# Modulation with the vector stationary inside the normalisation, rows by way of DRAM, an early output weight, a late router, and expert rows added to x by the scatter

## The chip, the cores and the metric

The kernel runs on the 8 cores of one Trainium2 chip. Every core runs the same program on two of the 16 batch elements, with no traffic between cores. The metric is the time of one execution in device microseconds (us), taken on the slowest core; a time is the median of several runs.

## The reference, cut to what matters

```python
mod = silu(c) @ w_mod + b_mod                      # 6 x 1024 columns per batch element
sh_a, sc_a, ga_a, sh_f, sc_f, ga_f = split(mod, 6) # and the same of c_ctx for ctx
h = rms(x, norm_mix) * (1 + sc_a) + sh_a           # 2048 tokens x 1024
...                                                # neighbourhood attention and two-way gated scan of h
x = x + ga_a * (concat(na_out, hg_out) @ w_out)
h = rms(x, norm_ffn) * (1 + sc_f) + sh_f
g, e = h @ w_grp + b_grp, h @ w_exp + b_exp        # router: 4 groups, 4 experts in each
...                                                # best group, its two best experts, a weight for each
x = x + ga_f * sum_over_the_2_experts(weight * ((silu(h @ w1[e]) * (h @ w3[e])) @ w2[e]))
out = rms(x, norm_final)
```

All is float32 in and out; most products inside run in bfloat16.

## The kernel before, in words

The program of a core is written by hand, one function per stage and engine, each waiting on semaphores for named events. Stages, in order: `p0`, then for each batch element b (0 and 1) `p1`, `na`, `hg` and `pc`, then dispatch, `moe` and `fin`. Nearly all stages begin with `enter`, which waits until PE, ACT, DVE and POOL have ended the stage before. Engines work strictly in their written order, and so does each queue of DMA issues (SP's, and POOL's among its own work).

- **p0** (L370 to L432) computes `mod`. SP loads `w_mod` in 12 pieces of 1024x512 (2 MB) into two buffers. PE (L404) makes 32 products for each piece: a 128x128 block of the weights is the stationary operand, the three vectors (two of c, one of c_ctx) are the moving one. `modT` holds the result by column: channel on the partition.
- **p1** (L437 to L498) turns 16 tiles of x and 2 of ctx, 128 tokens each, into `hT` and `hcT`, channel on the partition. Per tile: ACT squares and sums (L456) and takes a root, DVE makes the reciprocal and a diagonal matrix of it (L478), PE multiplies 8 blocks of x with that matrix (L496), which scales and transposes, and ACT (L465, odd tiles) or DVE (L485, even tiles) evict 8 pieces of 128x128 with scale and shift from `modT`.
- **na** and **hg** are attention and scan. They end in `mixT`. The last turn of hg's slot loop, g = 4, finishes the last head alone.
- **pc** (L1397 to L1640) opens by spreading three vectors over all partitions: `rep_dve`/`rep_pe` (L1377 to L1392) build 8 diagonal matrices per vector and multiply them with ones, for `gaA` (ga_a), `Af` and `Bf` (scale and shift of the second norm); a fourth such loop (L1422) makes the router's constant `crep`. SP loads `w_out` (4 MB) only after `enter`; DVE multiplies it by ga_a into `wo` (L1514, L1516). Then a loop over 16 tiles: PE projects (L1430), DVE adds x (L1529), stores go to `x_mixed`, ACT squares, PE transposes the tile (L1437), DVE scales (L1537), POOL shifts into `hx` (L1630). After every fourth tile comes the router: logits by PE (L1445, float32), a transposition (L1450), `route` on DVE (L1557 to L1619: some 40 small dependent operations), in whose midst PE counts ranks by prefix sums (L1456 to L1460), and POOL scatters the four tiles' rows to `h_sorted` (L1641), two scatters for each tile.
- **dispatch** (L1649) works out on DVE which expert each of NBLK = 81 blocks of 128 sorted rows has. `gaF` (ga_f) is spread by `rep_dve`/`rep_pe` here.
- **moe**: 81 steps in three interleaved runs, each with a weight buffer `wx` that is loaded (3 MB) only where the expert changes. Per step: POOL issues the gather of rows (L1713), the gather of weights (L1703) three steps ahead, and the scatter of the result (L1722). PE transposes (L1748), makes the first two products (L1765, L1771) and the third (L1780). ACT makes silu (L1791), DVE the product u (L1827) and the copy of the transposed rows (L1810); ACT (L1803) and DVE (L1834) evict one half each of the 128x1024 result, times the token's weight. The row goes to `y_pairs`, which has two rows for each token, so no two scatters touch the same row, and scatter t waits only for the landing of scatter t-3.
- **fin**: per tile of 128 tokens SP loads 1 MB of `y_pairs` and 0.5 MB of `x_mixed`; DVE adds the pair (L1886) and multiplies by `gaF` (L1888), POOL adds x (L1901), ACT squares and takes the root (L1874 to L1878), DVE scales (L1895), SP stores 0.5 MB.

Of the kernel before, what the change touches and what calls it, by code (L numbers as in the profile page):

```python
# [22 lines left out]
PER_RUN = 27  # L23
NBLK = RUNS * PER_RUN
# [103 lines left out]
def program(known, NB=2):  # L128
# [3 lines left out]
    with ExitStack() as es:  # L132
# [28 lines left out]
        hs_d = nc.dram_tensor("h_sorted", [16 * CAP, ROW], I32).ap()  # L161
        x1_d = nc.dram_tensor("x_mixed", [NB, SEQ, D], F32).ap()
        y_d = nc.dram_tensor("y_pairs", [NB * SEQ * 2, D], F32).ap()
# [16 lines left out]
        WO, GA = sem("wo_loaded", 16), sem("rows_loaded", 16)  # L180
        X1S = [sem("x1_stored%d" % i, 16) for i in range(3)]
# [5 lines left out]
        XF = [sem("x1_loaded%d" % i, 16) for i in range(3)]  # L187
        YF = [sem("y_loaded%d" % i, 16) for i in range(3)]
# [58 lines left out]
        wv = A.take("wv", [128, 8, 512], BF16)  # L247
        Vw = A.take("Vw", [128, 4, 8, 520], BF16)
# [4 lines left out]
        krot = A.take("krot", [128, 4, 1024], BF16)  # L253
        bias = [A.take("bias%d" % i, [128, 24 * 128], F32) for i in range(2)]
# [24 lines left out]
        qe = [[A.take("qe%d%d" % (i, d), [128, SEQ], BF16) for d in range(2)] for i in range(2)]  # L279
# [91 lines left out]
        def p0_sp(sp):  # L371
# [1675 lines left out]
```

## Time and profile before

| | us |
|---|---|
| median of 3 runs | 2708.87 |
| lowest and highest run | 2696.57, 2735.01 |
| profiled execution, its own time | 2724.07 |
| its span, slowest core (core 3) | 2722.5 |

The profiled execution's time is the span of its slowest core and 1.6 us around it. Busy shares of the span: PE 67%, DVE 48%, ACT 36%, POOL 38%. The times of engines are sums over the whole program; what bounds a stage is read from the stage's own window. PEclk is the clock that TensorE was granted: 1.00 stands for 2.4 GHz, 0.50 for 1.2 GHz. DMA share is the mean busy share of the core's 16 DMA engines. "issue" as a releaser means that the engine waited for nothing that the profile shows.

### The profile page before, as it was taken

What the parts mean: (1) busy time and instruction counts of PE and PEld (TensorE: products, weight loads), DVE (VectorE), ACT (ScalarE), POOL (GpSimd) and SP (SyncE); (2) the same over time, 40 slices, a digit from 0 to 9 for tenths busy, and PEclk for the clock granted to TensorE, in tenths of its full rate; (3) what the DMA queues carried; (4) which work ended last, traced back from release to release, by engine and by line L of the source; (5) the groups of instructions that cost most, each with busy time, mean ns of one, the idle gap of its engine ahead of it and who ended that gap; (6) DMA issues with size and microseconds to landing.
All of it is one profiled execution on the core that took longest, in us unless ns stands there. A gap on an engine that the chain in (4) does not pass through costs nothing.

```text
span 2722.5 us, 49745 instructions; the slowest of 8 cores (2660.3 to 2722.5 us)
## 1 busy us (share of the span) xinstructions
PE 1822.5 (67%) x17376; PEld 1302.9 (48%) x17376; DVE 1310.1 (48%) x3197; ACT 982.9 (36%) x1918; POOL 1046.2 (38%) x1155
## 2 busy tenths in 40 slices
PE   7977766766755765767777665772788888887000
PEld 7975344545443325344445454331666666665000
DVE  0003477466575444277456665554333333333656
ACT  0007366555551326356556661330111111111222
POOL 0000455255450441265255551243244444442454
PEclk9999898878776887999877885885899999999555
DMA  6656532286863547632187654445465454434998
GB/s 159 151 128 198 124 108 77 32 105 91 113 94 109 163 132 195 173 106 83 42 111 103 94 86 124 135 152 185 174 232 173 164 183 152 168 116 155 306 332 307
DMA packets 109446, 396.89 MB, mean 146 GB/s; under 512 B 25357, under 2 KB 37901, under 8 KB 97936
## 3 DMA queue, kind: packets, MB, share of 16 engines
q0 software_dynamic: 44208, 191.24, 30.8%
q1 hardware_dynamic: 64992, 202.47, 23.7%
q8 instruction: 142, 2.33, 0.4%
q14 instruction: 104, 0.85, 0.1%
HBM read 575.19 MB, written 147.52 MB: 265 GB/s over the span
## 4 chain that ended last, share of the span: by engine, by line
PE 44%; DVE 14%; issue 11%; ACT 10%; DMA 10%; another core or an unknown queue 6%; POOL 2%; SPq 1%; DVEq 1%; ACTq 0%; POOLq 0%
PE ps L877 6%; PE ps L404 6%; PE ps L1430 5%; DMA yf<-y_pairs 4%; PE ps L1765 4%; PE ps L1780 3%; PE ps L888 3%; PE ps L1771 3%; PE ps L596 3%; DMA wx<-wexp_bf,widx 2%; PE ps L1445 2%; PE ps L607 1%; DVE sh L761 1%; DMA xst<-x 1%
## 5 line engine op out<-in xcount | busy, mean ns | idle before, releaser
L1791 ACT ACTIVATE sa<-ps 128x512 f32<-128x512 f32 x81 | 48.4, 598 | 487.3 <-PE ps L1771 251.9
L877 PE MATMUL ps<-hT,hgw 128*128 128x512 bf16 x768 | 207.0, 423 | 2.0 <-ACT mixT L738 2.0
L1827 DVE TENSOR_TENSOR uT<-sa,ps 128x256 bf16<-128x256 f32 x162 | 62.6, 419 | 295.4 <-ACT sa L1791 238.5
L1771 PE MATMUL ps<-hTb,wx 128*128 128x128 bf16 x2592 | 174.4, 220 | 41.9 <-issue 40.8
L1722 POOL DMA_INDIRECT y_pairs<-ysb,yidx x81 | 81.6, 1008 | 292.3 <-DVE hTb L1810 124.9
L1771 PEld LDWEIGHTS ps<-hTb,wx 128*128 128x128 bf16 x2592 | 151.2, 98 | 55.5 <-issue 55.2
L1780 PE MATMUL ps<-wx,uT 128*128 128x512 bf16 x648 | 154.9, 381 | 33.9 <-DVE uT L1827 28.7
L404 PE MATMUL ps<-scT,wst 128*128 128x3 f32 x768 | 164.0, 353 | 18.1 <-DMA wst<-w_mod 18.1
L1630 POOL TENSOR_TENSOR hx<-t,Bf 128x1024 bf16<-128x1024 f32 x32 | 75.1, 2352 | 258.7 <-ACT junk L1471 134.4
L1765 PEld LDWEIGHTS ps<-hTb,wx 128*128 128x128 bf16 x2592 | 156.6, 100 | 33.8 <-issue 17.5
L404 PEld LDWEIGHTS ps<-scT,wst 128*128 128x128 f32 x768 | 163.9, 333 | 18.0 <-issue 18.0
L1765 PE MATMUL ps<-hTb,wx 128*128 128x128 bf16 x2592 | 163.8, 223 | 12.1 <-DMA wx<-wexp_bf,widx 9.0
L1312 DVE SCALAR_TENSOR_TENSOR Ws<-Ws,gin,ps 128x128 f32<-128x128 f32 x240 | 83.5, 348 | 174.0 <-PE ps L1115 106.2
L596 PE MATMUL ps<-hT,wqk 128*128 128x512 bf16 x512 | 138.1, 405 | 42.8 <-DVE rec L832 40.5
L710 ACT ACTIVATE Pt<-S 128x384 bf16<-128x384 f32 (+1 forms) x256 | 139.0, 582 | 66.7 <-DVE S L819 65.6
L766 POOL TENSOR_TENSOR sh<-sh,ropeS_s 128x512 f32<-128x512 f32 x64 | 81.4, 1271 | 203.0 <-DVE rec L832 120.8
L819 DVE SCALAR_TENSOR_TENSOR S<-ps,bias 128x384 f32<-128x384 f32 (+1 forms) x256 | 146.9, 616 | 3.7 <-PE ps L641 2.5
L1430 PE MATMUL ps<-wo,mixT 128*128 128x512 bf16 x512 | 132.7, 420 | 19.7 <-DVE wo L1516 19.7
L888 PE MATMUL ps<-hgw,hT 128*128 128x128 bf16 x2048 | 137.0, 230 | 7.7 <-issue 7.3
L1901 POOL TENSOR_TENSOR xf<-xf,ysum 128x1024 f32<-128x1024 f32 x32 | 102.1, 3190 | 103.9 <-DVE ysum L1888 103.9
L888 PEld LDWEIGHTS ps<-hgw,hT 128*128 128x128 bf16 x2048 | 128.7, 104 | 8.4 <-issue 8.3
L993 POOL TENSOR_TENSOR dm<-Bx 128x512 f32<-128x512 f32 x64 | 68.5, 1070 | 150.5 <-DVE Bx L970 150.5
(260 smaller groups left out, 4174.9 us busy)
## 6 DMA issues: line engine op xcount, KB each, us to landing
wexp_bf<-w_exp POOLq DMA_DIRECT2D x16, 3072.0 KB, 28.6
yf<-y_pairs SPq DMA_DIRECT2D x32, 1024.0 KB, 13.7
wst<-w_mod SPq DMA_DIRECT2D x12, 2048.0 KB, 10.7
bias<-biasg SPq DMA_DIRECT2D x16, 1152.0 KB, 5.3
xst<-x SPq DMA_DIRECT2D x32, 512.0 KB
xin<-x SPq DMA_DIRECT2D x32, 512.0 KB
x_mixed<-x SPq DMA_DIRECT2D x32, 512.0 KB
xf<-x_mixed SPq DMA_DIRECT2D x32, 512.0 KB, 10.3
```

The costliest lines, as they stand in the source:

```text
L404: i = pe.e.matmul(pb[:, cc * 8:cc * 8 + 3], wst[j % 2][:, k, cc * 128:(cc + 1) * 128], scT[:, k, :], start=k == 0, stop=k == 7)
L596: i = pe.e.matmul(pb, w[:, k, c0:c0 + 128], hT[:, k, tile * 512:(tile + 1) * 512], start=k == 0, stop=k == 7)
L710: act.e.activation(Pt[hh][:, s % 4, 0:nl * 128], S32[(2 * s + hh) % 4][:, 0:nl * 128], AF.Exp).then_inc(*done(ACT, "exps", b, j, s, hh))
L819: dve.e.scalar_tensor_tensor(S32[u % 4][:, 0:nl * 128], bank(2 * (s % 2) + hh)[:, 0:nl * 128], 0.125, bias[n % 2][:, at:at + nl * 128], AL ...
L877: o = pe.e.matmul(pb, w[:, k, :], hT[:, k, t512(i)], start=k == 0, stop=k == 7)
L888: o = pe.e.matmul(pb[:, ti * 128:(ti + 1) * 128], lhs, w[:, k, :], start=k == 0, stop=k == 7)
L1312: dve.e.scalar_tensor_tensor(Ws[dr][(i + 1) % 4][:], Ws[dr][i % 4][:], gin[h % 2][dr][:, c:c + 1], bank(3)[:, (c % 4) * 128:(c % 4 + 1) * ...
L1430: o = pe.e.matmul(pb[:, nh * 512:(nh + 1) * 512], mixT[:, kc, i * 128:(i + 1) * 128], wo[:, kc, nh * 512:(nh + 1) * 512], start=kc == 0, s ...
L1765: o = pe.e.matmul(bank(t % 2)[:, fc * 128:(fc + 1) * 128], w[:, k * 512 + fc * 128:k * 512 + (fc + 1) * 128], h[:, k, :], start=k == 0, st ...
L1771: o = pe.e.matmul(bank(2 + hf)[:, (fc % 2) * 128:(fc % 2 + 1) * 128], w[:, 4096 + k * 512 + fc * 128:4096 + k * 512 + (fc + 1) * 128], h[: ...
L1780: o = pe.e.matmul(bank(6 + nh), uT[t % 2][:, kc, :], w[:, 8192 + kc * 1024 + nh * 512:8192 + kc * 1024 + (nh + 1) * 512], start=kc == 0, s ...
L1901: pool.e.tensor_tensor(xf[i % 3][:], xf[i % 3][:], ysum[i % 2][:], ALU.add).then_inc(*done(POOL, "x2", i))
```

## The change

Seven edits, in the order of the program.

1. **Modulation.** `mod_pe`: the vectors (128x3) are the stationary operand and a piece of `w_mod` (128x512) the moving one, 8 products for each piece of 512 columns. The row result (3x512) is copied by ACT (`mod_keep`) and turned to columns by 4 transpositions (`mod_turn`). Three weight buffers in place of two. Ten of the 12 pieces are spread over p1 of batch element 0, the last two (ga_f) over p1 of element 1.
2. **Normalisation.** DVE scales the tile of x itself in place (128x1024), PE transposes four tiles into one bank, and ACT and DVE evict pieces of 128x512, with alternate k. x has 8 buffers in place of 4.
3. **Rows by DRAM.** The columns of `modT` and `A_f` are transposed to rows, stored to a small DRAM tensor `mod_rows`, and loaded back spread over 128 partitions: `gaA`, `Af`, `Bf`, `gaF`. All `rep_dve`/`rep_pe` are gone.
4. **Early output weight.** The loads of `gaA` and `w_out` wait for the last gates of hg (`last_gates`), not for its end; the 8 scalings are done within hg's g = 4, four on POOL and four on DVE. The router's constant is made there too, from a broadcast copy of the shift.
5. **Late router.** Logits, transposition, `route`, ranks and `place` (the second half of the old `route`) stand at slots i = 5, 6, 6, 9, 9 after each group of four tiles, with projections between them; the logits and the ranks have banks of their own.
6. **Expert rows added to x.** NBLK is 79. Both halves of a step's result are evicted by DVE, times a row `gar` that holds ga_f times the token's weight, for whichever batch element the token is of (ACT `gar0`, then DVE). The scatter adds into `x_mixed` (`compute_op=ALU.add`), and scatter t waits for the landing of scatter t-1.
7. **fin** loads one tile of `x_mixed` (five buffers), squares, scales and stores it. `y_pairs`, the pair sum, the product with ga_f and POOL's addition are gone.

```diff
+            for k in range(8):
+                i = pe.e.matmul(bank(6 + j % 2)[0:3, :], scT[:, k, :], wst[j % 3][:, k, :], start=k == 0, stop=k == 7)
-                    i = pe.e.matmul(PS[t % 4][:, k * 128:(k + 1) * 128], xst[t % 4][:, k * 128:(k + 1) * 128], Dm1[t % 3][:], start=True, stop=True)
+            dve.e.tensor_scalar(xst[i % 8][:], xst[i % 8][:], rstd[:, i:i + 1], None, ALU.mult).then_inc(*done(DVE, "p1x", b, i))
...
+                    o = pe.e.transpose(bank(key)[:, (i % 4) * 128:(i % 4 + 1) * 128], xst[i % 8][:, k * 128:(k + 1) * 128], ident32[:])
...
+        def row(b, n):
+            return rows_d[b:b + 1, n * D:(n + 1) * D].partition_broadcast(128)
...
+        def last_gates(E, b):
+
+            E.wait_ge(*when(DVE, "qe", b, 3, 1, 3))
+            E.wait_ge(*when(ACT, "gin", b, 3, 1))
+            E.wait_ge(*when(PE, "s0", b, 3, 1))
+            E.wait_ge(*when(DVE, "ohn", b, 2, 0))
...
+                    if g == 4 and s in (6, 8, 10, 12):
+                        wo_scale(pool, POOL, b, s // 2 - 3)
...
+                if i - 2 < NT and i % 4 == 1 and i > 2:
+                    logits(pe, b, (i - 2) // 4)
+                if i - 3 < NT and i % 4 == 2 and i > 3:
+                    by_token(pe, b, (i - 3) // 4)
+                if i - 6 >= 0 and i % 4 == 1 and i > 6:
+                    rank(pe, b, (i - 6) // 4)
...
-            pool.wait_ge(*when(ACT, "ysb", t))
             pool.wait_ge(*when(DVE, "ysb", t))
             pool.wait_ge(*when(DVE, "yidx", t))
-            if t >= 3:
-                pool.wait_ge(*when(YSC[t % 3], t - 3))
+            if t:
+                pool.wait_ge(*when(YSC[(t - 1) % 3], t - 1))
+            pool.e.indirect_dma_start(out=x1_d.rearrange("b s d -> (b s) d"), out_offset=bass.IndirectOffsetOnAxis(ap=yidx[:, i:i + 1], axis=0), in_=ysb[t % 3][:], in_offset=None, bounds_check=pool.bound_y, oob_is_err=False, compute_op=ALU.add).then_inc(*done(YSC[t % 3], t))
...
+                dve.e.scalar_tensor_tensor(gar[t % 2][:], gaF[1][:], gt[t % 2][:, 0:1], gar0[t % 2][:], ALU.mult, ALU.add).then_inc(*done(DVE, "gar", t))
...
+                for nh in range(2):
+                    o = dve.e.tensor_tensor(ysb[t % 3][:, nh * 512:(nh + 1) * 512], bank(6 + nh), gar[t % 2][:, nh * 512:(nh + 1) * 512], ALU.mult)
```

PE at the start of the program, before: all modulation (`wst` is a piece of `w_mod`, `scT` the vectors), then the tiles of x (`xst`).

```order
L404 MATMUL ps<-scT,wst_73 128x3 x32
L404 MATMUL ps<-scT,wst_74 128x3 x32
...
L404 MATMUL ps<-scT,wst_74 128x3 x32
L496 MATMUL ps<-Dm_0_80,xst_75 128x128 x8
L496 MATMUL ps<-Dm_1_81,xst_76 128x128 x8
```

The same place now (`mrow` is the row result of one piece).

```order
L450 MATMUL ps<-wst_94,scT 3x512 x8
L450 MATMUL ps<-wst_95,scT 3x512 x8
L462 MATMUL ps<-ident_45,mrow_83 128x3 x4
L450 MATMUL ps<-wst_96,scT 3x512 x8
L462 MATMUL ps<-ident_45,mrow_84 128x3 x4
L450 MATMUL ps<-wst_94,scT 3x512 x8
L462 MATMUL ps<-ident_45,mrow_83 128x3 x4
L462 MATMUL ps<-ident_45,mrow_84 128x3 x4
L558 MATMUL ps<-ident_45,xst_74 128x128
```

Four pieces now stand ahead of the first transposition of x, in place of 12, and a piece is 8 products in place of 32.

POOL in moe, one step before: rows (`hrow`), weights (`wx`), result (`ysb`). In brackets are the semaphores that are waited for.

```order
L1713 DMA hrow_230<-h_sorted,hidx 128x516
L1703 DMA wx_227<-wexp_bf,widx 128x12288
L1722 DMA y_pairs<-ysb_239,yidx 8192x1024
```

One step now.

```order
L1913 DMA hrow2_234<-h_sorted,hidx_256 128x516 [waits h_gathered2]
L1903 DMA wx2_231<-wexp_bf,widx_257 128x12288 [waits pe_done,expert_loaded2]
L1921 DMA x_mixed<-ysb2_243,yidx_258 4096x1024 [waits dve_done,y_scattered1]
L1913 DMA hrow0_232<-h_sorted,hidx_256 128x516 [waits h_gathered0]
```

The scatter from buffer 2 waits for the landing of the one from buffer 1, the step before; the next step's gathers stand behind it.

DVE in moe, one step before (`uT` is the product u, `hTb` the transposed rows).

```order
L1827 TENSOR_TENSOR uT_236<-sa_234,ps 128x256 x2
L1810 COPY hTb_231<-ps 128x1024
L1813 TENSOR_TENSOR is_258<-hrow_230,eI 128x1
L1815 SCALAR_TENSOR_TENSOR gat<-hrow_230,is_258 128x1
L1816 SCALAR_TENSOR_TENSOR yidx<-is_258,off,hrow_230 128x1
L1834 TENSOR_SCALAR ysb_238<-ps,gat 128x512
```

One step now.

```order
L2028 TENSOR_TENSOR uT_240<-sa_238,ps 128x256 x2
L2005 COPY hTb_235<-ps 128x1024
L2008 TENSOR_TENSOR is_260<-hrow_234,eI 128x1
L2010 SCALAR_TENSOR_TENSOR gat<-hrow_234,is_260 128x1
L2011 TENSOR_TENSOR yidx<-off,hrow_234 128x1
L2015 TENSOR_SCALAR gt_265<-hrow_234,gat 128x1
L2017 TENSOR_TENSOR gt_265<-gat,gt_265 128x1
L2034 SCALAR_TENSOR_TENSOR gar_271<-gaF_245,gt_266,gar_1_269 128x1024
L2040 TENSOR_TENSOR ysb_242<-ps,gar_271 128x512 x2
```

Two operations of one column, one of 1024 columns and a second half of the result are new on DVE.

## Rows read from the trace of the kernel before

**Rows 1.** Stages: length; busy PE, PEld, DVE, ACT, POOL; PEclk; DMA share; GB/s.

```profile
0.00:183.00 183.00, 163.97 (x768) 163.91 (x768) 8.71 (x59) 4.49 (x6) 1.51 (x6) 1.00 0.55 141
...
183.00:254.50 71.50, 41.75 (x288) 38.83 (x288) 30.83 (x114) 51.50 (x127) 1.60 (x3) 0.93 0.76 197
...
835.00:871.70 36.70, 18.41 (x64) 14.89 (x64) 22.87 (x55) 0.00 (x0) 0.00 (x0) 0.50 0.46 158
...
871.70:1027.60 155.90, 111.99 (x520) 50.73 (x520) 73.88 (x240) 46.17 (x108) 63.32 (x40) 0.83 0.45 139
...
1027.60:1098.50 70.90, 42.43 (x288) 40.16 (x288) 30.84 (x110) 49.62 (x122) 9.43 (x11) 0.82 0.81 224
...
1863.60:1916.00 52.40, 9.54 (x32) 7.42 (x32) 23.18 (x50) 0.00 (x0) 15.58 (x14) 0.50 0.77 273
...
1916.00:2509.00 593.00, 503.23 (x6480) 398.41 (x6480) 209.22 (x567) 96.76 (x163) 238.40 (x236) 0.98 0.47 165
...
2511.00:2722.50 211.50, 0.00 (x0) 0.00 (x0) 131.77 (x96) 54.15 (x129) 102.10 (x32) 0.50 0.91 310
```

**Rows 2.** Groups by line, 0 to 300 us: busy, mean ns, idle before.

```profile
L404 PE MATMUL ps<-scT,wst 128*128 128x3 f32 x768 | 164.0, 353 | 18.1 <-DMA wst<-w_mod 18.1
```

**Rows 3.** Timeline in hg: start, length (us), engine, line.

```profile
791.79 0.58 POOL L529 DMA_DIRECT2D wexp_bf<-w_exp  x1
...
800.76 0.22 ACT L1015 ACTIVATE gin<-gin 128x16 f32<-128x16 f32 x1 [0.93 <-POOL gin L1011]
```

**Rows 4.** DMA issues: KB each, median us from issue to landing.

```profile
wexp_bf<-w_exp POOLq DMA_DIRECT2D x16, 3072.0 KB, 28.6
...
wo<-w_out SPq DMA_DIRECT2D x2, 4096.0 KB, 15.9
```

**Rows 5.** Groups by line, 820 to 1090 us.

```profile
L1392 PE MATMUL ps<-Dg,ones 128*128 128x128 f32 x48 | 14.4, 455 | 7.8 <-DVE Dg L1381 7.1
...
L1516 DVE SCALAR_TENSOR_TENSOR wo<-wo,hgn,gaA 128x1024 bf16<-128x1024 f32 x4 | 4.9, 1280 | 0.0
...
L1630 POOL TENSOR_TENSOR hx<-t,Bf 128x1024 bf16<-128x1024 f32 x16 | 37.5, 2352 | 129.9 <-ACT junk L1471 67.2 <-DVE t L1537 62.6
```

**Rows 6.** Timeline of the pc loop and its router.

```profile
889.98 3.62 PE L1430 MATMUL ps<-wo,mixT 128*128 128x512 bf16 x16
...
894.30 3.62 PE L1430 MATMUL ps<-wo,mixT 128*128 128x512 bf16 x16
...
898.72 7.04 PE L1445 MATMUL ps<-x1T,wrp 128*20 128x512 f32 x16
...
913.97 6.48 PE L1430 MATMUL ps<-wo,mixT 128*128 128x512 bf16 x16
...
918.83 0.69 DVE L1529 TENSOR_TENSOR x<-ps,xin 128x512 f32<-128x512 f32 x1
...
924.61 1.04 PE L1437 MATMUL ps<-ident,x 128*128 128x128 f32 x8
...
934.23 7.04 PE L1445 MATMUL ps<-x1T,wrp 128*20 128x512 f32 x16
```

**Rows 7.** Windows: experts' weights loading; last scatter with rows, by us.

```profile
1884.00:1916.00 32.00, 9.54 (x32) 7.42 (x32) 16.64 (x34) 0.00 (x0) 7.88 (x6) 0.50 0.96 351
...
2507.00:2508.00 1.00, 0.30 (x2) 0.00 (x0) 0.46 (x1) 0.50 (x1) 0.00 (x0) 1.00 0.58 233
...
2508.00:2509.00 1.00, 0.00 (x0) 0.00 (x0) 0.29 (x1) 0.19 (x1) 0.00 (x0) 1.00 0.72 291
```

**Rows 8.** Timeline at the end of moe and in fin.

```profile
2505.93 0.98 POOL L1722 DMA_INDIRECT y_pairs<-ysb,yidx  x1 [4.72 <-DVE uT L1827]
...
2519.11 1.23 DVE L1886 TENSOR_TENSOR ysum<-yf 128x1024 f32<-128x1024 f32 x1 [10.82 <-DMA yf<-y_pairs]
...
2533.70 3.37 DVE L1886 TENSOR_TENSOR ysum<-yf 128x1024 f32<-128x1024 f32 x1
```

**Rows 9.** Groups by line, 1900 to 2500 us.

```profile
L1834 DVE TENSOR_SCALAR ysb<-ps,gat 128x512 f32<-128x512 f32 x79 | 59.3, 751 | 75.2 <-PE ps L1780 69.3 <-issue 5.9
...
L1780 PE MATMUL ps<-wx,uT 128*128 128x512 bf16 x632 | 151.1, 381 | 33.9 <-DVE uT L1827 28.7 <-issue 4.7
```

More of the change, by code:

```diff
@@ L329, in program @@
         gaF = [A.take("gaF%d" % i, [128, D], F32) for i in range(NB)]
-        DgF = [A.take("DgF%d" % i, [128, 128], F32) for i in range(2)]
         nblk = A.take("nblk", [128, 16], F32)
@@ new lines, in p1_to, with p1_keep_act @@
+        def p1_to(b, c, k):
+            return (hT[:, k, c * 512:(c + 1) * 512], b) if c < 4 else (hcT[:, k, :], 2)
+        def p1_keep_act(act, b, c):
+            act.wait_ge(*when(DVE, "A_a"))
+            for k in range(0, 8, 2):
+                dst, n = p1_to(b, c, k)
+                act.wait_ge(*when(PE, "p1t", b, c, k))
+                act.e.activation(dst, bank(p1_key(b, c, k))[:, 0:128 * len(four(c))], AF.Identity, bias=modT[:, k, n:n + 1], scale=A_a[:, k, n:n + 1]).then_inc(*done(ACT, "p1h", b, c, k))
@@ new lines, in p1_dve @@
+            if b:
+                enter(dve, before(b))
+            for i in range(8):
+                p1_scale(dve, b, i)
+            if b == 0:
+                for j in range(4):
+                    mod_dve(dve, j)
+                dve.wait_ge(*when(DVE, "modT", 3))
+                for n in range(3):
+                    dve.e.scalar_tensor_tensor(A_a[:, :, n], modT[:, 8:16, n], 1.0, nmixT[:], ALU.add, ALU.mult).then_inc(*done(DVE))
+                V.here(DVE, "A_a")
+            for c in range(5):
+                p1_keep_dve(dve, b, c)
+                for i in four(c + 2) if c < 3 else ():
+                    p1_scale(dve, b, i)
+                if b == 0 and c:
+                    mod_dve(dve, 3 + c)
+                if b and c in (2, 3):
+                    mod_dve(dve, 8 + c)
@@ L487, in p1_dve @@
+            if b == 0:
+                mod_dve(dve, 8)
+                mod_dve(dve, 9)
+                dve.wait_ge(*when(DVE, "modT", 9))
+                dve.wait_ge(*when(CONST, "all"))
+                for n in range(NB):
+                    dve.e.scalar_tensor_tensor(A_f[:, :, n], modT[:, 32:40, n], 1.0, nffnT[:], ALU.add, ALU.mult).then_inc(*done(DVE))
+                V.here(DVE, "A_f")
+            rows_dve(dve, b)
             V.here(DVE, "end", ("p1", b))
         def p1_pe(pe, b):
-            enter(pe, before(b))
@@ L1462, in pc_pe, with logits @@
-            V.here(PE, "end", ("pc", b))
+                if i - 2 < NT and i % 4 == 1 and i > 2:
[4 more added lines that the diff above has]
+                    rank(pe, b, (i - 6) // 4)
+            V.here(PE, "end", ("pc", b))
+        def logits(pe, b, q):
+            pe.wait_ge(*when(ACT, "x1T", b, 4 * q + 3))
+            pe.wait_ge(*when(DVE, "wrp", b))
+            claim(pe, [6], (ACT, ("LT", b, q)))
+            for k in range(8):
+                o = pe.e.matmul(bank(6)[0:20, :], wrp[:, k, :], x1T[q % 2][:, k, :], start=k == 0, stop=k == 7)
+            o.then_inc(*done(PE, "LT", b, q))
@@ L1622, in pc_pool @@
             enter(pool, ("hg", b))
-            for i in range(NT + 3):
+            for i in range(NT + 7):
                 if i < NT:
```

579 lines of the change are left out of this document (339 added, 240 removed).

## The prediction, written before the result was known

> **What bounds the kernel now.** I read the windows by stage first [rows 1], since the busy shares of the whole span mix stages with different limits. Each window says which engine is full and what is empty. To 183 us PE is busy 164 us with modulation, 768 short passes, while DMA stands at a share of 0.55. From 835 to 871.7 and again at 1671.6 to 1708 ACT and POOL do nothing, PE is half busy at the low clock, and the window is a chain of small PE and DVE work plus the load of `w_out`. The pc loop is 155.9 us with PE busy 112. Modulation aside, moe is the one long stage that PE fills, 503 of 593 us at clock 0.98. `fin` has DMA at 0.91 and 310 GB/s while no engine is full, so bytes bound it. Then I read the groups by line and the timeline where these windows have gaps.
>
> **The sum's base.** The profiled execution has a span of 2722.5 us and a time 1.6 above it; the median of the runs is 15.2 below that time. I sum against the span and subtract 15.2 at the end. Terms:
>
> **1. Start, 0 to 254.5 us.** What goes is 768 passes at 0.213 us (164.0 us in 768, [rows 2]). What comes per piece is 8 products with 512 moving columns. The nearest row is the router's logits, also 8 products of 512 float32 columns: 16 passes in 7.04 us [rows 6]. Ten pieces make 70 us, and 18 tiles at 1.04 us for 8 transpositions [rows 6] make 19: PE has 89 us. The DMAs have 10 pieces of 2.1 MB and 18 tiles of 0.52 MB, 30.4 MB. The two nearest rates are `w_out`, 4.19 MB in 15.9 us (264 GB/s, [rows 4]), and the weights of the experts at 351 GB/s [rows 7]; I take 300 between them: 101 us, more than PE's 89. With some 6 us of lead (small loads are issued first) and 13 of tail (the last piece's 7 of PE, its turn, eviction of the last tiles) the stages end at about 120: −134 us. Bounds: −150 at 351 GB/s, −60 if pieces and tiles go one after the other (89 plus 101 us).
>
> **2. p1 of element 1**, 70.9 us now with DMA at 0.81 and 224 GB/s, PE 42 us and ACT 50 us busy [rows 1]. The eviction on 512 columns unloads ACT and DVE. It moves 15.9 MB; the last two pieces of `w_mod` (4.2 MB) come in beside it. I take 62 us: −9; between 0 and −25.
>
> **3. From the end of hg to the first projection, 36.7 us in each element** [rows 1]. The 48 passes of spreading (14.4 us of PE, [rows 5]) and the wait for `w_out` go. The load is now issued at the last gates, 801 us [rows 3]. It isn't alone there: POOL's cast of an expert's weights, 3 MB issued at 791.8 and 28.6 us long, runs across it [rows 3, 4]. 4.2 MB beside it, at 15.9 us alone, end at about 825 to 829. The scalings stand at slots 6 to 12 of g = 4, DVE is at slot 6 at about 817, so DVE, in whose order the attention's work of hg is queued behind the scaling, stands for 8 to 10 us there, and four scalings at 1.28 us [rows 5] add 5. So of 36.7 us some 13 stay, moved into hg: −24 each, −48. Bounds: −70 (load landed before 817), −30 (it lands at 835, all scaling behind).
>
> **4. The pc loop.** A router comes every 35.5 us (898.72 and 934.23, [rows 6]). In it PE stands from the end of the logits to 913.97, and DVE, busy with `route`, adds x again only at 918.83. With the late router the work is the same, so the sum of PE's work binds: four tiles at 4.33 us (889.98 to 894.30), 7.04 for logits and about 1 for the small products, 25.4; DVE's `route` in two portions still delays projections somewhat, so I take 28 per cycle. Three cycles at 7.5 are 22.5 and the collisions at the last one roughly cancel the last tile's longer tail (the router follows the last tile by as many slots as before). −23 each, −46. POOL's 2.35 us per tile [rows 5] is below 4.33. Bounds −70 (all stalls go) and −20.
>
> **5. Rows by DRAM.** Four small stores and four spread loads, with their issues standing in SP's queue ahead of the stores of p1: +4 (0 to +10). `gaF` is needed in moe only; its present building at 1904 us lies beside the first weights' loading, DMA share 0.96 to 1916 [rows 7], so nothing is gained there.
>
> **6. moe**, 593 us for 81 steps, 7.3 each, bound by PE [rows 1]. Two steps less: −14.5. DVE gets the second half of the result and `gar`: it is busy 209 us now, 2.6 a step [rows 1], with one half at 0.75 [rows 9]; added are 1.28 for `gar` (as the scaling with two inputs of 1024 columns, [rows 5]), 0.69 to 0.75 for the half (an operation with PSUM and SBUF, 918.83 in [rows 6]) and some 0.4 for two small ones: 5.0 of 7.3 us. It fits. PE waits 28.7 us in 81 steps for the product u [rows 9]; `gar` stands behind u in DVE's order, and I leave that wait as it is. The added wait is POOL's: scatter t for the landing of scatter t−1. Behind it on POOL stand the gather of rows and of weights, each 1.0 us, and PE waits for the rows. The plain scatter, issued at 2505.93 [rows 8], moved its 0.52 MB in 2507 to 2509 [rows 7], so it had landed 3.0 us after its issue began. The sum has to read the destination as well, at least another 1.8 us at that rate: 5 to 6 us. A step leaves about 6.3 (7.3 less one issue), so it fits narrowly; but where an expert changes, 3 MB at 351 GB/s is 9 us and delays a landing: I take +10, between 0 and +60. Term: −4.5.
>
> **7. fin**, 211.5 us now for 32 tiles of 2.1 MB [rows 1]. 1.05 MB per tile is left: 33.5 MB, at 310 to 350 GB/s 96 to 108 us, with first load and last store about 12: 114. −97; between −60 and −105. Its engines have no more than DVE 1.3 and ACT 1.6 us for a tile of 3.3.
>
> **Sum.** −134 −9 −48 −46 +4 −4.5 −97 = −334.5: span 2388, run 2389.6, at the level of the median 2374.
>
> **A rule against term 6.** The row first: DVE's addition of two SBUF inputs takes 1.23 us alone and 3.37 beside POOL's addition [rows 8]. The Trainium skill, "SBUF — State Buffer", section "Who interferes with whom", says that a DVE instruction with two SBUF inputs contends with a GpSimd instruction that reads SBUF; by that rule, the trace agrees. `gar` has two SBUF inputs (`gaF`, `gar0`), and POOL in moe has nothing but DMA issues, whose index reads are the only reading. By that rule `gar` could be drawn out as in fin; this is rival C.
>
> **Rivals.**
>
> *A. The accumulating scatter sets the pace of moe.* For: both scatter and gather share the DMA engines at a share of 0.47, and the scatter is now serial. Against: 5 to 6 us by the estimate above. If a landing takes 8.3 to 8.8 us, a step is that plus the next issue, 9.3 to 9.8, some 2.4 us more on the 72 or so steps that carry rows (64 at the least, as 8192 pairs fill 64 blocks of 128, and 79 at the most): +173 over the forecast, 2547.
>
> *B. The start runs at TensorE's lower level.* The transposition of a tile and the short product rows leave PE waiting for DMA, and after waits it is at 0.50 in the windows from 835 and 1863.6 [rows 1], where 1.2 GHz is granted. A piece then takes 14 us instead of 7, PE has 89 + 89 us and more than DMA's 101: +66 over the forecast, 2440. Against: p1, with DMA waits, had 0.93 [rows 1]. The Trainium skill, "TensorE: Matmul & The Clock Gate", section "Part 4: PE-mode transpose", says that transpositions don't count as activity for the full clock in the way products do; no row here shows it, as the transpositions in the loop at 924.61 stand between products.
>
> *C. `gar` slowed by the shared port*, as above: 3.4 in place of 1.28 us, DVE's step 7.2 to 7.3 plus waits, 7.8: 79 times 0.55, +43: 2417.
>
> *D. The change does not do in fin what it says*: tiles stay at 5 us since load and store alternate on a queue, +55: 2429. Against: 310 GB/s now with the same queue.
>
> *E. Slower than before.* One mechanism: every 4 KB row of the sum is read and written one after the other, so that the transfer's 1.8 us become five or six times as long. The forecast lies 335 below the time before. That is used up where each of 79 steps costs 335/79, 4.2 us more, and the kernel is 2% slower at 4.9 more: a step of 12.2, a landing 11.2 us after its issue. At six times 1.8 (10.8 us of transfer and the 1.2 around it) a landing takes 12.0, and the step is 13.0 to 13.2: 79 times 13.2, less the 588 of term 6, is 455 over the forecast, about 2829. Against: 233 and 291 GB/s in the two microseconds of the plain scatter [rows 7] show that its rows go to all engines at once.
>
> **How the numbers follow.** Forecast 0.62, A 0.14, B 0.14, C 0.05, D 0.02, E 0.03. The time is that of the forecast, 2374. Its own range is 2300 to 2450, from the bounds of terms 1, 3, 4 and 7, which won't all fall to one side. B, C and D lie within 2290 to 2500, A and E above: 0.17, and some 0.03 for a gain beyond the bounds, make 2 in 10. A measurement of this kernel tells about 2% (54 us) from no change; the forecast and A to D lie below 2655, but for 0.02 of A's with a landing near 10 us, and E above 2763: faster 0.95, same 0.02, slower 0.03.
>
> **What would show each step.** Start: the windows to the first `hT` product end near 120 us, PE's clock 0.9 or more, `w_mod`'s issues without gaps (B: clock 0.5 there). hg to pc: no window without ACT and POOL; DVE idle in hg waiting for `wo` around 817 to 827. Loop: logits every 28 us. moe: steps of 7.3 us, POOL's idle time released by the landing of the scatter at under 1 us a step; A and E show POOL waiting for it in every step, PE waiting for rows, and steps of 9 or 13 us. C: `gar`'s mean above 2 us. fin: about 3.4 us a tile, DMA share above 0.9. The prediction is wrong if moe is longer than 640 us, if the first two stages take over 170, or if fin stays above 140.

## The result, and the profile after

The changed kernel takes 2570.39 us (median of 4 runs, 2558.2 to 2572.85), the kernel before 2721.94 in the runs beside it. The ratio is 0.946, with a 95% interval from 0.937 to 0.956. The forecast was 2374, range 2290 to 2500: 335 us less were expected against the profiled span, and 151 came. A ratio, with its interval, is taken from the fast executions of a kernel alone; without its two slow ones of five the median of `best_t3` is 2392.64, and in the profiled runs of `m_plain` and `r_split` cores 4 to 7 had a lower granted clock than the others (0.78 to 0.80).

The cores differ, in moe above all, so stages are compared here by the median of the eight cores, each stage taken from the first or last instruction of a line that stands at its border (first v product, first projection, last entry of `route`, first transposition of rows, last scatter, last scaling of `fin`). The expected −5 of p1 of element 1 is term 2 (−9) with term 5 (+4).

| stage | before | after | expected | measured |
|---|---|---|---|---|
| 0 to first v product | 253.9 | 156.7 | −134 | −97 |
| na and hg, to the first projection, b=0 / b=1 | 619.6 / 610.2 | 598.4 / 597.2 | −24 each | −21 / −13 |
| pc loop, b=0 / b=1 | 151.7 / 153.4 | 146.6 / 148.4 | −23 each | −5 / −5 |
| p1 of element 1 | 73.7 | 86.1 | −5 | +12 |
| dispatch | 55.5 | 53.2 | 0 | −2 |
| moe | 544.8 | 643.4 | −4.5 | +99 |
| fin | 207.9 | 106.2 | −97 | −102 |

The medians add up to −134, 200 us short of the forecast. The forecast was added up from core 3, the slowest of before, whose moe took 593 us; against it the slowest core of now, core 1 with 646, is 53 us longer in moe, and not 99. The unchanged stages moved too: in the experiments below that leave them as they are, na and hg took 600 to 608 and 597 to 610 us, so up to 10 us of the −21 and −13 may be chance.

The windows of the changed kernel, core 1, in the columns of [rows 1]: two of the start, then the pc loop, two of p1 of element 1, moe and fin.

```profile
30.00:60.00 30.00, 11.73 (x23) 2.35 (x24) 7.85 (x20) 13.24 (x27) 0.00 (x0) 0.61 0.96 299
60.00:90.00 30.00, 28.62 (x115) 10.83 (x113) 8.13 (x26) 9.60 (x19) 0.00 (x0) 0.97 0.49 163
...
761.00:911.00 150.00, 112.18 (x520) 51.47 (x520) 87.22 (x240) 45.42 (x108) 62.60 (x40) 0.85 0.43 144
911.00:940.00 29.00, 6.64 (x27) 5.51 (x28) 7.80 (x17) 14.02 (x28) 9.77 (x11) 0.56 0.90 236
940.00:970.00 30.00, 12.29 (x46) 6.43 (x45) 9.22 (x16) 9.86 (x18) 0.00 (x0) 0.61 1.01 267
1812.50:2459.00 646.50, 508.51 (x6320) 410.33 (x6320) 371.40 (x869) 139.29 (x159) 293.93 (x231) 0.91 0.64 151
2465.00:2571.00 106.00, 0.00 (x0) 0.00 (x0) 41.05 (x32) 53.51 (x129) 0.00 (x0) 0.50 0.95 317
```

`fin` is what was forecast: half the bytes at the same rate, 317 GB/s. In moe PE is busy for nearly the same time as before, 509 us, but in 646 and with a granted clock of 0.91 where it had 0.98: PE waits. The groups by line of moe say what for (busy, mean ns, then idle time and what ended it), and the last line is from the answer on PE's transpositions of the rows, L1947 (idle us, times):

```profile
L1962 PE MATMUL ps<-hTb,wx 128*128 128x128 bf16 x2528 | 174.8, 234 | 72.6 <-DMA wx<-wexp_bf,widx 63.3 <-ACT gar L1998 6.0 <-DVE is L2008 3.1
...
L1921 POOL DMA_INDIRECT x_mixed<-ysb,yidx x79 | 129.9, 1644 | 301.8 <-DMA x_mixed<-ysb,yidx 273.0 <-issue 14.7 <-DVE uT L2028 7.3
...
L2034 DVE SCALAR_TENSOR_TENSOR gar<-gaF,gt,gar 128x1024 f32<-128x1024 f32 x79 | 101.0, 1279 | 0.2 <-issue 0.2
...
  DMA hrow<-h_sorted,hidx: 113.4, 30
```

POOL stands 273 us for the landing of the scatter before, in 66 of 78 steps. Its gathers stand behind that wait, so PE waits for weights (63 us) and for rows (113 us in 30 steps; in the kernel before 7.0 us, once). The issue of an adding scatter takes 1.64 us, of a plain one 0.98 [rows 8]. The DVE row answers rival C: `gar` takes 1.28 us, not 3.4. The timeline of POOL shows one step after another:

```profile
2108.86 1.61 POOL L1921 DMA_INDIRECT x_mixed<-ysb,yidx  x1 [6.98 <-DMA x_mixed<-ysb,yidx]
2110.74 1.05 POOL L1913 DMA_INDIRECT hrow<-h_sorted,hidx  x1 [0.27 <-PE ps L1968]
2112.06 1.00 POOL L1903 DMA_INDIRECT wx<-wexp_bf,widx  x1 [0.27 <-issue]
2116.66 1.61 POOL L1921 DMA_INDIRECT x_mixed<-ysb,yidx  x1 [3.60 <-DMA x_mixed<-ysb,yidx]
```

The step is 7.8 us here, 643/79 = 8.1 in the mean. Where no scatter is awaited yet, at the start of moe, PE transposes the rows of two successive steps at these times, 5.74 us apart:

```profile
1820.60 0.61 PE L1947 MATMUL ps<-ident,hrow 128*128 128x128 bf16 x8
...
1826.34 0.61 PE L1947 MATMUL ps<-ident,hrow 128*128 128x128 bf16 x8
```

For the landing itself there are core 4's answers on the scatter's line, of the kernel before (L1722, plain) and of now (L1921, adding), and then the windows around the last scatter of core 1 (issued at 2458.35, with nothing else on the DMA engines):

```profile
DMA to landing us min/median/max: 2.1/3.7/18.5
...
DMA to landing us min/median/max: 2.7/6.5/13.5
```

```profile
2460.00:2461.00 1.00, 0.00 (x0) 0.00 (x0) 0.00 (x0) 0.00 (x0) 0.00 (x0) 0.50 2.10 66
2461.00:2462.00 1.00, 0.00 (x0) 0.00 (x0) 0.00 (x0) 0.00 (x0) 0.00 (x0) 0.50 0.00 0
2462.00:2463.00 1.00, 0.00 (x0) 0.00 (x0) 0.00 (x0) 0.00 (x0) 0.00 (x0) 0.50 0.61 98
2463.00:2464.00 1.00, 0.00 (x0) 0.00 (x0) 0.00 (x0) 0.00 (x0) 0.00 (x0) 0.50 1.10 213
2464.00:2465.00 1.00, 0.00 (x0) 0.00 (x0) 0.00 (x0) 0.00 (x0) 0.00 (x0) 0.50 0.74 143
2465.00:2466.00 1.00, 0.00 (x0) 0.00 (x0) 0.00 (x0) 0.00 (x0) 0.00 (x0) 0.50 0.03 4
```

The plain scatter of [rows 7, 8] was over 3.0 us after its issue began; this one takes about 6.7: a first burst at 2460, a microsecond of nothing, then the rest, slower than the plain one's 233 and 291 GB/s. The last scatters of cores 2, 4, 5 and 7, which have a record of their landing, took 6.1 to 6.9. In use the medians of the cores lie between 6.5 and 7.0 and the longest between 11.7 and 14.6, where the plain scatter of before had medians of 3.7 to 4.7 on cores 4 to 7, more than the 3.0 of its last one. From a landing to the next issue core 4 takes 0.77 us as the median. Landings of 7.1 us in the mean (the long ones count here) and these 0.8 make up the step of 8.1.

### The profile page after: what moved, and what is told of

It reads as the page before. It is cut to its first block, busy times and chain, and to the rows that moved or that the text cites. A ratio compares the mean times of both kernels' runs of the same rounds, so it can differ in the third digit from the quotient of the medians.

```text
span 2571.5 us, 47142 instructions; the slowest of 8 cores (2511.4 to 2571.5 us)
## 1 busy us (share of the span) xinstructions
PE 1681.2 (65%) x16278; PEld 1100.6 (43%) x16278; DVE 1371.5 (53%) x3220; ACT 1004.4 (39%) x1822; POOL 1019.1 (40%) x1125
## 3 DMA queue, kind: packets, MB, share of 16 engines
q0 software_dynamic: 43472, 191.25, 39.3%
## 4 chain that ended last, share of the span: by engine, by line
PE 32%; DMA 29%; DVE 13%; issue 12%; ACT 8%; SPq 2%; POOL 2%; DVEq 1%; another core or an unknown queue 0%; ACTq 0%; POOLq 0%
DMA x_mixed<-ysb,yidx 16%; PE ps L1048 6%; PE ps L1059 3%; DMA wo<-w_out 3%; PE ps L1621 3%; PE ps L767 3%; DMA xst<-x 3%; DMA out<-ost 3%; PE ps L1643 2%; PE ps L450 2%; DMA wx<-wexp_bf,widx 2%; PE ps L1962 2%; DVE sh L932 2%; PE ps L1968 1%; DMA hrow<-h_sorted,hidx 1%
## 5 line engine op out<-in xcount | busy, mean ns | idle before, releaser
L1921 POOL DMA_INDIRECT x_mixed<-ysb,yidx x79 | 129.9, 1644 | 301.8 <-DMA x_mixed<-ysb,yidx 273.0
L1998 ACT ACTIVATE gar<-gaF,gt 128x1024 f32<-128x1024 f32 x79 | 90.8, 1150 | 402.7 <-DVE gt L2017 395.9
L1962 PEld LDWEIGHTS ps<-hTb,wx 128*128 128x128 bf16 x2528 | 166.5, 106 | 98.6 <-issue 87.4
L1976 PE MATMUL ps<-wx,uT 128*128 128x512 bf16 x632 | 162.7, 403 | 4.6 <-DVE uT L2028 4.6
L1968 PEld LDWEIGHTS ps<-hTb,wx 128*128 128x128 bf16 x2528 | 151.9, 101 | 6.7 <-issue 6.6
L1621 PE MATMUL ps<-wo,mixT 128*128 128x512 bf16 x512 | 125.2, 402 | 1.9 <-ACT mixT L1418 1.9
L1947 PE MATMUL ps<-ident,hrow 128*128 128x128 bf16 x632 | 50.3, 224 | 114.3 <-DMA hrow<-h_sorted,hidx 113.4
L1551 POOL TENSOR_SCALAR Tf<-Ws,gin 128x128 bf16<-128x128 f32 x128 | 75.3, 603 | 125.5 <-DVE Ws L1487 88.5
L450 PE MATMUL ps<-wst,scT 128*3 128x512 f32 x192 | 96.8, 664 | 37.2 <-DMA wst<-w_mod 29.2
```

Source lines behind the costliest of these rows:

```text
L450: i = pe.e.matmul(bank(6 + j % 2)[0:3, :], scT[:, k, :], wst[j % 3][:, k, :], start=k == 0, stop=k == 7)
L1621: o = pe.e.matmul(pb[:, nh * 512:(nh + 1) * 512], mixT[:, kc, i * 128:(i + 1) * 128], wo[:, kc, nh * 512:(nh + 1) * 512], start=kc == 0, s ...
L1921: pool.e.indirect_dma_start(out=x1_d.rearrange("b s d -> (b s) d"), out_offset=bass.IndirectOffsetOnAxis(ap=yidx[:, i:i + 1], axis=0), in_ ...
L1962: o = pe.e.matmul(bank(t % 2)[:, fc * 128:(fc + 1) * 128], w[:, k * 512 + fc * 128:k * 512 + (fc + 1) * 128], h[:, k, :], start=k == 0, st ...
L1968: o = pe.e.matmul(bank(2 + hf)[:, (fc % 2) * 128:(fc % 2 + 1) * 128], w[:, 4096 + k * 512 + fc * 128:4096 + k * 512 + (fc + 1) * 128], h[: ...
L1976: o = pe.e.matmul(bank(6 + nh), uT[t % 2][:, kc, :], w[:, 8192 + kc * 1024 + nh * 512:8192 + kc * 1024 + (nh + 1) * 512], start=kc == 0, s ...
```

## The experiments

### What sets the pace of moe

`m_wait3` changes the wait alone:

```diff
-            if t:
-                pool.wait_ge(*when(YSC[(t - 1) % 3], t - 1))
+            if t >= 3:
+                pool.wait_ge(*when(YSC[t % 3], t - 3))
```

(and `fin` waits for the last three scatters). Three sums are then in flight, of blocks from the three runs, at least 26 blocks apart. A group of experts whose rows filled more than 26 blocks could put one token into two of them, and an addition could be lost, so it is an experiment, and not a kernel for any data.

> The scatter adds as in the changed kernel, but scatter t waits for the landing of scatter t-3 in place of t-1. Theory (the serial wait sets the pace): moe falls from 643 to about 500 to 560 us and the kernel from 2570 to about 2460. Rival (the traffic of the sum itself, or POOL's longer issue of 1.6 us, sets the pace): moe stays above 600 us, as three sums in flight share the same DMA engines.

Measured: 2484.94 us (2470.13 to 2523.39), ratio 0.909 (0.895 to 0.923), in place of the 2460 expected. moe is 546 us as the median of the cores, and POOL's wait for a scatter has left the list of its waits (core 1):

```profile
L1921 POOL DMA_INDIRECT x_mixed<-ysb,yidx x79: 1552/1608/1634, 1827.4 to 2364.0; - x79
its engine sat idle before it (us, times) until:
  DVE ysb L2040: 62.1, 39
  DVE uT L2028: 57.6, 28
```

The sum's traffic and the issue of 1.6 us are all still there, so they don't set the pace; waiting for each landing does. The next two write plainly, with `, compute_op=ALU.add` deleted from the scatter; `m_plain` keeps the wait for t−1.

> The scatter of moe writes its rows plainly, without adding; each still waits for the landing of the one before. It leaves out the sum: x_mixed keeps the row of the expert that came last. moe of the changed kernel takes 643 us as the median of the cores, 8.1 us a step. Theory (landing of an accumulating scatter sets the pace, and it is long because the destination is read too): a plain one lands about 3 us after its issue, so moe falls to 500 to 560 us. Rival 1 (waiting for each scatter sets the pace, whatever the scatter does): stays above 620. Rival 2 (DVE's added work or the reading of rows sets the pace): stays above 620.

Measured (one run, 2628.3 us): moe 571 us as the median, 527 to 588 on six cores and 668 and 715 on cores 0 and 1. The median lies just above the 500 to 560 expected and well below the 620 of both rivals. On core 2, with a moe of 569 us and a granted clock of 0.84, POOL waits for a landing only 14 times:

```profile
  DMA x_mixed<-ysb,yidx: 79.6, 14
  DVE uT L2028: 54.3, 28
```

The median landing is 3.4 us on core 6, in place of 6.5 to 7.0.

> Plain scatter and the wait for t-3. It leaves out the sum as well. This is moe with the new work of DVE alone. Theory: as m_plain and m_wait3, or up to 20 us less, 490 to 550 us. Rival (DVE's or ACT's added work costs something): above 580.

Measured (one run, 2664.91 us): moe 526 us as the median, 515 to 548 on six cores, 613 and 752 on cores 2 and 3. What lengthened two cores in each of the plain runs was not found. On core 3 of this run DVE waits 269 us before the product u, in 59 steps, for something that the profile can't name (6.9 us in 3 steps on core 1), and the third product then has a median of 631 ns in place of 379. The kernels with the sum show nothing like it, and the reading here uses medians. In one table, moe's median:

| | waits for t−1 | waits for t−3 |
|---|---|---|
| plain | 571 | 526 |
| adding | 643 | 546 |

The sum alone costs 20 us, the wait alone 45 (with the lengthened cores in both medians), both together 117: a landing of 6.8 us does little harm while three may overlap, and waiting costs less than half as much where a landing takes 3.4. DVE's new work is in all four and costs nothing that shows: 526 us for 79 steps is 6.7 each, as before (544.8/81).

### The output weight

In the changed kernel DVE stood in hg, with `w_out` issued at 699.6. Its wait, and the windows of that time:

```profile
739.54 3.10 DVE L1586 SCALAR_TENSOR_TENSOR wo<-wo,hgn,gaA 128x1024 bf16<-128x1024 f32 x1 [23.37 <-DMA wo<-w_out]
```

```profile
699.50:705.00 5.50, 2.61 (x20) 1.89 (x20) 1.64 (x5) 1.28 (x3) 2.84 (x5) 0.50 0.90 101
...
715.00:720.00 5.00, 3.14 (x32) 2.88 (x32) 1.17 (x3) 0.99 (x3) 0.00 (x0) 0.74 1.00 118
725.00:730.00 5.00, 0.00 (x0) 0.00 (x0) 0.00 (x0) 0.00 (x0) 0.00 (x0) 0.50 1.01 359
```

The DMA engines are full at 101 to 118 GB/s while the cast of an expert's weights runs (issued at 689.8, landing after 31 us as the median), and only behind it at 359. `h_cast` issues that cast later:

```diff
-                    if g < 4 and s in (6, 13):
+                    if g < 4 and s in (6, 13) and (g, s) != (3, 13):
                         cast(pool, 8 * b + 2 * g + (s == 13))
...
+                    if g == 4 and s == 12:
+                        cast(pool, 8 * b + 7)
```

> The last cast of an expert's weights in each element, issued some 10 us before the load of the output weight, is issued after the four scalings of POOL. The load lands 39 us after its issue in the changed kernel and DVE stands for 23 us. Theory (the cast fills the DMA engines at 110 GB/s and the output weight waits behind it): the load lands in 18 to 24 us, DVE's wait falls under 8 us, and the stretch from the first v product to the first projection loses 12 to 20 us in each element. Rival (the broadcast loads of rows and the four other loads beside it take the time): landing stays above 33 us and nothing is gained.

Measured (2537.39 us): the load of `w_out` lands after 15.6 us on core 1 and 18.8 on core 0, waits for it on core 1 are 1.8 us in all, and the stretch from v to the projections is 582.5 and 580.1 us in place of 598.4 and 597.2. The loop is 4 to 6 us longer, with the cast now in it, so 12 us are left for each element. The theory holds, the rival doesn't.

### The loop

These rows of the changed kernel are one router's excursion, in order of time:

```profile
808.05 0.23 DVE L1776 TENSOR_TENSOR M<-M,M 128x64 bf16<-128x64 f32 x1
808.30 1.29 DVE L1715 TENSOR_TENSOR x<-ps,xin 128x512 f32<-128x512 f32 x2
809.68 1.06 ACT L1671 ACTIVATE junk<-x 128x1024 bf16<-128x1024 f32 x1 [7.11 <-DVE x L1715]
811.42 1.06 ACT L1683 ACTIVATE x1T<-ps 128x512 f32<-128x512 f32 x2
812.63 1.61 PE L1628 MATMUL ps<-ident,x 128*128 128x128 f32 x8 [4.65 <-ACT rt L1696]
```

`route` held DVE from 800.8 to 808.3. The addition of x stood behind it, ScalarE's square behind that, ScalarE's copy of a tile that had been transposed long before behind the square, and PE behind the copy. The first three routers are 31.4 and 33.2 us apart. `r_act` puts the copy ahead of the square on ScalarE (the two blocks of `pc_act` change places).

> In the projection loop ScalarE copies the transposed tile before it squares the next tile, in place of after. In the changed kernel the square waits for DVE's addition, which stands behind 7.4 us of route, and PE's next transposition waits 4.7 us for the copy behind it. Theory (order on ScalarE passes DVE's delay on to PE): the wait falls from 4.7 to about 1.5 us, the distance of two routers from 31.4 to 28 or 29 us, the loop of 147 us loses 6 to 12. Rival (DVE's own row of instructions is the bound, PE would wait for the addition just as long): the loop loses less than 3 us.

Measured (one run, 2572.39 us): PE's wait is 1.86 us and ended by the addition itself; the first three routers are 26.9 and 27.4 us apart; the loops are 141.4 and 143.4 us, −5 each, just short of what was expected, since one transposition before the last router still waits 9 us for DVE. The rival's "less than 3" is refuted. `r_split` also cuts `route`:

```diff
                     route(dve, b, t // 4)
+                t = i - 4
+                if 0 <= t < NT and t % 4 == 3:
+                    route_b(dve, b, t // 4)
```

> As r_act, and route is cut in two halves of 4 us at two successive slots, with the exponentials one slot later. Theory (it is the uncut 7.4 us of route on DVE, longer than the two projections that PE has ahead, that stops PE): no wait above 1 us is left in a cycle, which is 25.5 to 27 us, and the loop loses 12 to 20 us against 147. Rival (DVE's sum of work, not its being in one piece, is the bound): no more than r_act gives.

Measured (one run, 2594.77 us): loops of 137.8 and 139.6 us, −9 each, and on cores 0 to 3 alone 137.7 and 139.4 for 148.8 and 149.0. That is more than `r_act` gives, and less than the 12 to 20 expected. The theory failed in the cycle: the first three routers are 27.3 and 28.4 us apart, no closer than in `r_act`, with waits of 2.3 and 2.7 us left. What the cut gave is at the last router, where PE's wait fell from 9.1 to 3.8 us. Part of what holds DVE in the cycle is its own operation beside POOL's shift into `hx` (core 1):

```profile
803.91 2.36 POOL L1847 TENSOR_TENSOR hx<-t,Bf 128x1024 bf16<-128x1024 f32 x1 [5.20 <-DVE rt L1776]
...
803.95 2.35 DVE L1777 TENSOR_TENSOR rt<-rt 128x16 f32<-128x16 f32 x1
```

An operation of 16 columns, which takes 0.17 us otherwise, ends with POOL's operation of 1024. The 2.2 us lost here are about as long as the wait of 2.3 that PE has behind it, though no run shows that the one is the cause of the other. The same stands in the changed kernel: L1751, one of `route`, takes 1.56 us from 801.83, and POOL's shift runs from 801.01 for 2.35. Some 1.4 of the 7.4 us of `route` are this. No run moves POOL's shift away from `route`, so what the loop would gain by it is open. With both edits the loop is 14 us shorter than before, of 23 forecast.

### The start

PE at the beginning of the changed kernel, and two rows of SP's queue:

```profile
14.14 8.77 PE L450 MATMUL ps<-wst,scT 128*3 128x512 f32 x16 [14.14 <-DMA wst<-w_mod]
33.27 9.45 PE L450 MATMUL ps<-wst,scT 128*3 128x512 f32 x16 [10.35 <-DMA wst<-w_mod]
50.51 0.55 PE L462 MATMUL ps<-ident,mrow 3*128 3x3 f32 x4 [7.80 <-ACT mrow L457]
58.27 8.89 PE L450 MATMUL ps<-wst,scT 128*3 128x512 f32 x16 [7.21 <-DVE modT L469]
68.36 7.03 PE L450 MATMUL ps<-wst,scT 128*3 128x512 f32 x16 [0.86 <-DVE modT L469]
```

```profile
14.29 15.69 SPq L384 DMA_DIRECT2D nffnT<-nffnT  x1
...
37.20 4.61 SPq L505 DMA_DIRECT2D xst<-x  x8
```

A piece takes the 7.03 us of the forecast at full clock, and 8.8 to 9.5 behind a wait. But the tiles of x are issued only at 37 us, and the copy and the addition that PE waits for stand behind squares and scalings of x. `s_pool` makes POOL's loads of attention weights wait for the fifth piece (one added wait in `na_first_pool`).

> POOL's three loads of weights for the attention (2 MB, issued at 12 us in the changed kernel, at 184 before) wait for the fifth piece of modulation. The stretch to the first v product is 157 us as the median of the cores. Theory (these loads share the DMA engines in the first 60 us, in which PE stands 40 us for pieces of w_mod): it falls by 5 to 10 us, to 147 to 152. Rival (the order of the other loads, eight tiles of x ahead of the fourth piece, and the low clock are what counts): within 3 us of 157.

Measured (one run, 2573.97 us): 159.8 us. The rival's number came, and these bytes cost nothing that shows. `s_first` moves the first evictions of modulation:

```diff
+            if b == 0:
+                mod_keep(act, 0)
+                mod_keep(act, 1)
             for i in four(0):
                 p1_square(act, b, i)
             if b == 0:
-                mod_keep(act, 0)
+                mod_keep(act, 2)
```

and the same for `mod_dve` on DVE.

> In the first stage ScalarE copies the rows of the first two pieces of modulation ahead of the squares of x, and DVE adds the bias to them ahead of the scaling of x; the third piece stands between the two groups of four tiles. In the changed kernel PE waits 7.8 us for such a copy and 7.2 us for such an addition, both behind work on x, whose tiles are issued at 37 us only. Theory (the order on ScalarE and DVE holds PE back at the start): these two waits go, the fourth piece begins at 55 to 62 us in place of 68, and the stage of 157 us loses 6 to 14. Rival (PE then waits for the load of w_mod for as long, bytes bound the stage): less than 3 us.

Measured (one run, 2562.39 us): 154.2 us, −2.5, the rival's number, and hardly clear of chance: the runs that leave this stage alone have 157 to 159 us. The two waits of PE went (third piece at 43.97), and the fourth piece then waits 9.4 us for its load. `s_all` adds the order of loads (four tiles, fourth piece, four tiles, fifth piece, constants last).

> As s_first, and the loads are issued in the order of need: four tiles of x, the fourth piece, four tiles, the fifth piece, and the small constants after these. In the changed kernel SP stands from 14 to 37 us at the small constants behind three pieces, and only then issues x. Theory (the order of the loads is the other part of the loss): the stage falls to 135 to 147 us. Rival (the sum of bytes, 38 MB at 250 to 300 GB/s, is all that counts): not below 150.

Measured (one run, 2550.8 us): 143.2 us, −13.5, within the theory's range and below the rival's 150: the fourth piece begins at 53.58. Order on three queues of work (SP's, ScalarE's and DVE's) makes up over a third of the 37 us that the step missed. For the rest no run was made; what the trace shows is 38 MB where 30.4 had been counted (the biases and tables of `na` are loaded in this stretch too), PE at 8.6 to 9.5 us in five of the ten pieces, and DMA engines with nothing to do (SP issues nothing from 48.8 to 80.4 us, and the share is 0.49 from 60 to 90).

### The last two pieces

`p_ten` leaves out the loads, products and evictions of pieces 10 and 11.

> The last two pieces of modulation (ga_f) are left out, load and products, and ga_f is 1 in their place. p1 of the second element takes 86 us in the changed kernel against 74 before, with DMA at a share of 0.9 to 1.0. Theory (the stage is bound by bytes, and 4.2 MB more are 4.2 MB / 250 GB/s, 17 us): it falls to 68 to 74 us. Rival (the new way of scaling and transposing is itself slower than the old): it stays above 80 us.

Measured (one run, 2575.87 us): 77.8 us in place of 86.1. The two pieces cost 8 us, half of what their bytes alone would give; some 4 us against before stay. Neither expectation is met. The 4.2 MB would seem to fill gaps in part, and where the 4 us come from is open.

### The orders together

`best_t1` has `s_all`, `r_split` and `h_cast`; `best_t3` has the wait of `m_wait3` besides.

> The changed kernel with the order of s_all at the start, route in two halves as in r_split, and the last cast after the scalings as in h_cast; moe as it is. If the gains add: 10 to 20 us at the start, 16 in each element from h_cast less 5 in each loop, 9 in each loop from r_split: 2570 less 50 to 70, about 2510. If a later wait takes them back: above 2540.

Measured: 2501.27 us, ratio 0.925 (0.919 to 0.931). Stages: 143.9 at the start, 582.2 and 581.2 for na and hg, 137.8 and 140.6 for the loops, moe 640. The gains add: 69 us less, of 50 to 70 expected.

> As best_t1, with scatter t waiting for the landing of t-3. Theory (the serial scatter and the orders at the start, in hg and in the loop are independent losses): a further 95 us less than best_t1, about 2415, close to the forecast of 2374. Rival: moe above 600 again, since the sums collide with each other.

Measured: 2421.43 us (2390.53 to 2444.37), ratio 0.883 (0.877 to 0.890), moe 541.8. moe is 98 us below `best_t1`, as expected, so the serial scatter and the orders of work are independent losses. `best_t1` is the version to take for any data; `best_t3` needs the bound on the routing that was named above.

## Why the prediction was wrong

Terms 6, 4, 1, 2 and 3 all missed, and all to the same side. By the medians term 6 has 103 of the 200 us and the others the rest; by the slowest cores it has 57 of 184. Neither part decided alone: with the wait of `m_wait3` the time is 2485, within the stated range, and with the orders of `best_t1` 2501, at its edge. One of the signs that the prediction named for being wrong, moe above 640 us, came.

**Term 6, moe, failed, and it is the largest miss.** It said that the adding scatter lands in 5 to 6 us and that a step leaves 6.3. The landing is 6.5 to 7.0 us as a median, 7.1 in the mean on core 4, and up to 14.6. And the 6.3 were too many: 7.3 us a step was that of core 3, the slowest; the median core had 6.7, so the room was 5.7. The plain landing of 3.0 was that of one scatter alone at the end, and those in moe took 3.7 to 4.7. The estimate of "another 1.8 us" for reading the destination left out the pause in the windows above, and that the issue costs 0.66 us more. Rival A names the mechanism, with 0.14, and its 2547 lies near the result, but not by its own price: it asked for a step of 9.3 to 9.8 us and 168 us more in moe, and 8.1 and 99 came; that the sum comes near is luck, as the other terms lost the rest. Its mechanism, POOL waiting in nearly every step and PE for rows, is what `m_wait3` shows. The Trainium skill, "DMA: Bandwidth & Descriptors", section "Rules for kernel authors", says that an accumulate reads its destination and writes it later, with nothing holding the bytes between, and asks for a wait on the earlier DMA's semaphore; the wait that this rule asks for is the price that was paid. The trace shows the longer landing and not the reading itself: the windows from 2460 to 2466 hold 524 KB, the size of the result once, and 66 of them are in the first burst.

**Term 1 was mis-sized:** −97 for −134. It took the longer of two sums, bytes and PE's work, for the length of the stage. PE was busy 106 us in place of 89, the bytes were 38 MB in place of 30.4, and that neither could run freely for the first 60 us, because x, ScalarE and DVE stood in the way of one another, was not looked for. Rival B had part of it: the clock is 0.61 from 30 to 60 us, but behind waits, and the transpositions of x at 76 to 92 us run in a window at 0.97.

**Term 2 had the wrong sign:** +12 for −9. The stage was at a DMA share of 0.81 before, and 4.2 MB were added to it, for which `p_ten` shows 8 us. Without them it is still 4 us longer than before, so the faster evictions that the term counted on gave nothing that shows.

**Term 3:** −21 and −13 for −24 each. The step that failed is the landing of `w_out` beside the cast: 24 to 28 us were taken, and it took 39.3. The cast was given a share of the engines, and the load moved at full rate only behind it. DVE stood 23.4 us, not 8 to 10.

**Term 4:** −5 for −23 each. The sum of PE's work (25.4) was right and no bound: 7.4 us of `route` in one piece are longer than the 4 to 5 us that PE has ahead. The fault is in "28 per cycle": measured 31.4 and 33.2, with each wait also costing clock (a projection of 4.79 and 5.74 us behind it, 3.62 otherwise), and in the last router, where PE waits 9.1 us. `r_act` gives 26.9 and 27.4, so most of the miss in the cycle is the order on ScalarE, and not that `route` is uncut.

**Term 5** is lost in the spread of the cores; **term 7** held: −102 for −97, and with it rival D fell. Rival E (0.03) fell too. **Rival C** fell by the 1.28 us of `gar`. What rival C feared does show where POOL computes: the scaling at 739.54 took 3.10 us beside POOL's own scaling, 1.27 later, and the small operations of `route` beside POOL's shift are the same. The Trainium skill, "SBUF — State Buffer", section "Who interferes with whom", says that an instruction of DVE with two inputs in SBUF contends with one of GpSimd that reads SBUF, and these rows agree. POOL's DMA issues did not do it to `gar`.

## What to carry to other kernels

A wait that makes transfers serial is priced by the mean landing in use, issue included, against the step of the median core and not of the slowest. An adding transfer is a different one from a write: where no row shows its time, a margin of 0.3 to 1.3 us is none. Where the sum of an engine's work says that a loop fits, look for the longest uncut piece of work on each engine and for what the next engine has ahead. Order on a third engine (ScalarE here) can double the delay, and in the cycle it cost more than the uncut piece. A cast from DRAM to DRAM like the one here is to be kept out of the time in which a load is awaited. And where an operation of DVE with two inputs of SBUF takes several times its usual length, look at what POOL computes at that moment.

## What the runs showed of the hardware

- An adding scatter of 512 KB takes 1.6 us to issue and 6.1 to 6.9 us to land alone (`after`, last scatters), a plain one 1.0 and 3.0. In moe the medians are 6.5 to 7.0 and, in the kernel before, 3.7 to 4.7.
- The cast of 3 MB holds the 16 DMA engines at shares of 0.9 to 1.0 with 101 to 118 GB/s, and a load of 4 MB beside it lands after 39.3 us, without it after 15.6 to 18.8.
- An operation of DVE on 16 columns with both inputs in SBUF lasts until POOL's operation of 1024 columns beside it ends: 1.56 us at 801.83 (changed kernel) and 2.35 at 803.95 (`r_split`), where its like takes 0.17.
- In `fin` a core moves 313 to 325 GB/s at a DMA share of 1.0 while the others do the same (core 5 of `m_plain3`), and 420 when it is the last one running (core 3 of the same run, 2600 to 2640 us).
